# First layer's memory keys and values: split halves instead of unsplit full-precision products

### Which function is being tuned?

```python
def memory_cross_attention(x, mem, wq, wkv, wo):
    bsz, s_len, _ = x.shape
    q = (x @ wq).reshape(bsz, s_len, X_HEADS, X_HEAD_DIM)
    kv = (mem @ wkv).reshape(bsz, mem.shape[1], 2, X_HEADS, X_HEAD_DIM)
    k, v = kv[:, :, 0], kv[:, :, 1]
    s = jnp.einsum('bshd,bmhd->bhsm', q, k).astype(jnp.float32) * (X_HEAD_DIM ** -0.5)
    p = jax.nn.softmax(s, axis=-1).astype(v.dtype)
    o = jnp.einsum('bhsm,bmhd->bshd', p, v).reshape(bsz, s_len, D_MODEL)
    return o @ wo

def second_block(...):
    for layer in range(DEPTH):
        mix = even_mixer(...) if layer % 2 == 0 else odd_mixer(...)
        x = layer_norm(ALPHA * x + mix, ln1_g, ln1_b)
        x = layer_norm(ALPHA * x + memory_cross_attention(x, mem, xq, xkv, xo), ln2_g, ln2_b)
        x = layer_norm(ALPHA * x + grouped_moe(...), ln3_g, ln3_b)
    return x
```

### What does the change do?

The 16 `xkv` chunks of the first layer are split like all others, and TensorE takes three passes of halves instead of one float32 product. The memory is split too: ScalarE rounds `memT` into `memh0`, VectorE subtracts it into `meml0`, both after the first input group. The splits of the chunks are set between the steps of the window attention on ScalarE and VectorE. Raw buffers come free after VectorE's subtraction instead of after TensorE's use.

```diff
@@ -204,6 +204,8 @@
         at = nc.alloc_sbuf_tensor_at
         memh = at("memh", [P, KB, S], F32R, offset=proj_at)
         meml = at("meml", [P, KB, S], F32R, offset=proj_at + 4 * KB * S)
+        memh0 = at("memh0", [P, KB, S], F32R, offset=RB_at)
+        meml0 = at("meml0", [P, KB, S], F32R, offset=xn_at)
         xrh = at("xrh", [P, NT, D], F32R, offset=xn_at)
         xrl = at("xrl", [P, NT, D], F32R, offset=tl_at)
         pick = at("pick", [P, NT, SLOTS], F32R, offset=gain_at)
@@ -622,7 +624,7 @@
                     ):
                         sp.dma_start(dst, src, allow_slow_non_contiguous=True).then_inc(par2_in, 16)
                     for j in range(4):
-                        load2(w["xkv"], j * 512, 512, split=False)
+                        load2(w["xkv"], j * 512, 512)
                 else:
 
                     hold(sp, e_lo, NC)
@@ -1039,17 +1041,24 @@
                 if l == 0:
                     for j in range(4):
                         split_chunks(4 if j < 3 else 2, W0)
+                        if j == 3:
+                            split_chunks(2)
                         if j == 0:
                             act.wait_ge(rs_given, RSQ * DEPTH + 1)
                         evac(n + j, hid[:, :, j * W0:(j + 1) * W0], True)
                         if j == 0:
                             turn_rows(9, memT)
+                            act.wait_ge(xT_act, 40)
+                            act.wait_ge(xT_dve, 40)
+                            nc.scalar.activation(memh0[:], memT, ACT.Copy).then_inc(mem_split, 1)
                     gains(3 * l, A[f"l{l}_ln1_g_2"], A[f"l{l}_ln1_b_2"])
+                    split_chunks(1)
                     act.wait_ge(par2_in, 176)
                     nc.scalar.activation(rws[:, :, 0], rw, ACT.Copy).then_inc(rw_split, 1)
                     n += 4
                     act.wait_ge(ang_ready, 1)
                     nc.scalar.activation(red, red, ACT.Sin).then_inc(hid_act, 1)
+                    split_chunks(2)
                     act.wait_ge(group_out, n + CR)
                     nc.scalar.activation(hid[:, :, 768:1792], hid[:, :, 768:1792], ACT.Gelu_apprx_tanh).then_inc(hid_act, 1)
                 else:
@@ -1060,17 +1069,20 @@
                     n += 2
                 if l == 0:
 
-                    q += 16
-                    for j in range(2):
-                        evac_turned(n + j, kT, j)
+                    split_chunks(2)
+                    evac_turned(n, kT, 0)
+                    split_chunks(2)
+                    evac_turned(n + 1, kT, 1)
                     act.wait_ge(hid_turned, 1)
                     nc.scalar.activation(qT2.rearrange("p q t n -> p (q t n)"), PS[:, 4:6, :].rearrange("p b n -> p (b n)"), ACT.Copy)
                     nc.scalar.activation(kT2.rearrange("p g t n -> p (g t n)"), PS[:, 6, :], ACT.Copy).then_inc(swT_ready, 1)
+                    split_chunks(4)
                     act.wait_ge(ex_asked, 1)
                     nc.scalar.activation(Sc, Sc, ACT.Exp)
                     nc.scalar.activation(srow, srow, ACT.Exp).then_inc(ex_ready, 1)
-                    for j in range(2):
-                        evac(n + 2 + j, vM[:, :, j * 512:(j + 1) * 512])
+                    evac(n + 2, vM[:, :, 0:512])
+                    split_chunks(3)
+                    evac(n + 3, vM[:, :, 512:1024])
                     n += 4
                     for half in range(2):
                         act.wait_ge(pT_psum, half + 1)
@@ -1579,9 +1591,9 @@
 
                 split_chunks(4)
                 if k == 1:
-                    dve.wait_ge(mem_split, 1)
+                    dve.wait_ge(mem_split, 3)
                     TTop(meml[:], memT, memh[:].bitcast(F32), ALU.subtract).then_inc(mem_split, 1)
-                    dve.wait_ge(mem_split, 2)
+                    dve.wait_ge(mem_split, 4)
                 dve.wait_ge(group_done, n + 1 + CR)
                 xs = x[:, :, 0:512]
                 nc.vector.scalar_tensor_tensor(out=xs, in0=xs, scalar=ALPHA, in1=PS[:, 0:2, :], op0=ALU.mult, op1=ALU.add).then_inc(group_out, 1)
@@ -1611,8 +1623,12 @@
             def window_attention():
                 for j in range(4):
                     split_chunks(4 if j < 3 else 2, W0)
+                    if j == 3:
+                        split_chunks(2)
                     if j == 0:
                         turn_rows(9, memT)
+                        dve.wait_ge(mem_split, 1)
+                        TTop(meml0[:], memT, memh0[:].bitcast(F32), ALU.subtract).then_inc(mem_split, 1)
                     if j == 1:
                         dve.wait_ge(gain_in[0], 16)
                         rsqrt(RSQ * DEPTH)
@@ -2530,9 +2555,9 @@
                         turn_rows(9, mem, False)
                 n += 4 if l == 0 else 2
                 if l == 0:
-                    turned(9)
+                    pe.wait_ge(mem_split, 2)
                     for j in range(2):
-                        group_turned(n + j, False)
+                        group_turned(n + j, True, (memh0, meml0))
 
                     pe.wait_ge(rope_ready, 2)
                     for q in range(4):
@@ -2557,7 +2582,7 @@
                         last = nc.tensor.transpose(PS[:, 4 + g // 4, (g % 4) * P:(g % 4 + 1) * P], sgw[:, g], ident)
                     last.then_inc(hid_turned, 1)
                     for j in range(2):
-                        memory_values(n + 2 + j)
+                        group2(n + 2 + j, 512, (memh0, meml0))
                     n += 4
                     pe.wait_ge(sgT_ready, 1)
                     pe.wait_ge(vg_ready, 1)
@@ -2663,7 +2688,7 @@
                 last.then_inc(rt_psum, 1)
                 if l == 0:
 
-                    pe.wait_ge(mem_split, 2)
+                    pe.wait_ge(mem_split, 4)
                     pe.wait_ge(acc_free, 1)
                     group_turned(34, True, (memh, meml))
                     group_turned(35, True, (memh, meml))
```

### What does the profiler show before the change?

One profiled execution on the slowest core, in us unless ns is written; L12 is line 12 of the kernel. 1 busy time (PEld: TensorE's weight loads), 2 busy tenths in 40 slices (PEclk: granted clock), 3 DMA queues, 4 the chain that ended last, 5 costly groups with the idle time before them and its releaser, 6 DMA issues.

```text
span 2522.8 us, 38725 instructions
## 1 busy us (share of the span) xinstructions
PE 2392.3 (95%) x14259; PEld 1991.8 (79%) x14306; DVE 1666.9 (66%) x2105; ACT 1175.7 (47%) x1433; POOL 101.6 (4%) x82
## 2 busy tenths in 40 slices
PE   9999999999999999999998989999999989999997
PEld 8998887998899888799886768986555776976554
DVE  5666766666666676666643566668888457568887
ACT  5554423443654542344432334447675333447674
POOL 0000041000000013000000000000000000000000
PEclk9999999999999999999999999999999999999998
DMA  6667403566566730366562424568996532569995
GB/s 199 185 182 234 126 1 98 162 189 185 157 185 203 221 92 1 101 184 190 177 193 92 151 92 142 167 215 311 327 338 230 181 109 76 169 216 316 324 340 204
DMA packets 386970, 458.11 MB, mean 182 GB/s; under 512 B 18542, under 2 KB 273170, under 8 KB 386706
## 3 DMA queue, kind: packets, MB, share of 16 engines
q1 hardware_dynamic: 381824, 446.35, 55.5%
q10 hardware_dynamic: 5010, 9.98, 1.2%
HBM read 451.56 MB, written 1.05 MB: 179 GB/s over the span
## 4 chain that ended last, share of the span: by engine, by line
PE 51%; issue 36%; DVE 8%; ACT 2%; POOL 2%; DMA 1%; SPq 0%; DVEq 0%; ACTq 0%; POOLq 0%; PEldq 0%
PE PS L2121 4%; PE PS L2123 4%; PE PS L2122 4%; PE PS L2010 3%; PE PS L2012 3%; PE PS L2011 3%; PE PS L2222 2%; PE PS L2027 2%; PE PS L2224 2%; PE PS L2028 2%; PE PS L2223 2%; PE PS L2029 2%; PE PS L2141 1%; PE PS L2516 1%; DVE wlo L1846 1%
## 5 line engine op out<-in xcount | busy, mean ns | idle before, releaser
L1210 DVE TENSOR_TENSOR wlo<-raw,whi 128x1024 fp32r<-128x1024 f32 x336 | 409.8, 1223 | 294.6 <-ACT whi L754 291.7
L754 ACT ACTIVATE whi<-raw 128x1024 fp32r<-128x1024 f32 x336 | 353.6, 1055 | 355.7 <-PE PS L2012 288.0
L2010 PE MATMUL PS<-xTh,whi 128*128 128x256 f32 x1792 | 508.3, 284 | 6.1 <-DVE xTl L1177 4.1
L2011 PE MATMUL PS<-xTl,whi 128*128 128x256 f32 x1792 | 507.0, 283 | 0.0
L2012 PE MATMUL PS<-xTh,wlo 128*128 128x256 f32 x1792 | 507.0, 283 | 0.0
L2010 PEld LDWEIGHTS PS<-xTh,whi 128*128 128x128 f32 x1792 | 343.5, 192 | 12.5 <-DVE xTl L1177 5.1
L2011 PEld LDWEIGHTS PS<-xTl,whi 128*128 128x128 f32 x1792 | 343.5, 192 | 4.0
L2012 PEld LDWEIGHTS PS<-xTh,wlo 128*128 128x128 f32 x1792 | 343.5, 192 | 0.0
L1846 DVE TENSOR_TENSOR wlo<-raw,whi 128x1024 fp32r<-128x1024 f32 x188 | 221.9, 1220 | 26.9 <-ACT whi L801 26.5
L801 ACT ACTIVATE whi<-raw 128x1024 fp32r<-128x1024 f32 x188 | 190.4, 1052 | 34.6 <-DMA raw<-in_l_e_down_dram 12.1
L2222 PE MATMUL PS<-whi,xTh 128*128 128x416 f32 (+2 forms) x480 | 180.7, 376 | 16.0 <-DVE xTl L1177 5.6
(11 more groups left out here) (492 smaller groups left out, 4508.1 us busy)
## 6 DMA issues: line engine op xcount, KB each, us to landing
raw<-in_l_e_gate_dram SPq DMA_DIRECT2D x128, 512.0 KB, 5.1
raw<-in_l_e_up_dram SPq DMA_DIRECT2D x128, 512.0 KB, 6.0
raw<-in_l_e_down_dram SPq DMA_DIRECT2D x128, 512.0 KB, 4.7
raw<-in_ffn_w_gate_dram SPq DMA_DIRECT2D x88, 512.0 KB, 5.4
raw<-in_ffn_w_up_dram SPq DMA_DIRECT2D x88, 512.0 KB, 6.3
raw<-in_ffn_w_down_dram SPq DMA_DIRECT2D x88, 512.0 KB, 3.4
raw<-in_w_in_dram SPq DMA_DIRECT2D x64, 416.0 KB, 4.0
raw<-in_l_xkv_dram SPq DMA_DIRECT2D x32, 512.0 KB, 3.8
```

The lines of the kernel that those rows point to most:

```text
L754: nc.scalar.activation(whi[:, m if slot is None else slot], raw[:, m, j], ACT.Copy).then_inc(hi_done[m], 1)
L1210: nc.vector.tensor_tensor(wlo[:, w], raw[:, m, j], whi[:, w].bitcast(F32), ALU.subtract).then_inc(lo_done[m], 1)
L2010: mm(out_, whi[:, m, ks], xTh[:, k, :], start=(k == 0), stop=False)
L2011: mm(out_, whi[:, m, ks], xTl[:, k, :], start=False, stop=False)
```

### What were the times without the change?

| | us |
|---|---|
| median of 3 runs | 2526.55 (2523.8 to 2529.41) |
| profiled execution, its own time | 2524.61 |
| span of the profiled execution | 2522.8 |
| TensorE busy (matmul) | 2392.3 (95%) |
| VectorE busy | 1666.9 (66%) |
| ScalarE busy | 1175.7 (47%) |

### What was expected?

TensorE was taken to set the pace: a 10.0 us ceiling from cheaper key and value products, less waits of 2.3, 2.4 and 2.3, left 3.0 us less. That gave 2523.5 us, between 2515 and 2531.

### What happened to the run time?

New time over old: 1.0022, so close to no change.

The changed kernel takes 2530.55 us (median of 20 runs, 2523.39 to 2535.16); the kernel before took 2524.81 us beside it (20 runs, 2517.04 to 2535.56). The ratio is 1.0022, with a 95% interval of 1.0013 to 1.0031: 0.22% slower, where 2523.5 us and a gain were forecast. The profiled execution took 2529.99 us.

A forecast was written before the change was run, and what follows sets the result against it.

The forecast's parts named there:

- the keys' gain: First layer's memory keys on TensorE: three passes take 23.0 us, waits included, instead of 28.1 us unsplit; 5.1 us less.
- the wait for GpSimd: VectorE's chain feeding the gating: a 3.01 us wait ahead of the last key chunk, taken as partly within the 23.0 us.
- strongest rival: Splits stand behind attention work waiting for TensorE; keys end no earlier, values stall, clock falls: about 2532 us; slower, 0.20.
- The stall of the values: In the slower case, the value products wait for ScalarE's exponential; no size of its own.
- The late start: Ahead of the first key product: TensorE loses 2.3 us to splitting the first chunk and 2.3 us to splitting the memory.
- the first split: First key chunk: its products start 2.3 us after its transfer lands, after ScalarE's rounding (1.05) and VectorE's subtraction (1.22).
- The memory's split: Halving the memory on ScalarE and VectorE takes about 4.5 us, of which TensorE loses perhaps 2.3 us.
- The value chunks ahead of the scores: Two value chunks are split before VectorE may read the scores, which TensorE needs: 2.4 us lost.
- The values' gain: First layer's memory values on TensorE: 23.0 us, assumed as for the keys, instead of 27.9 us unsplit; 4.9 us less.
- a lower clock: In the slower case, idle time lowers TensorE's granted clock once more, helping bring about 2532 us; no size of its own.

### Why was the prediction wrong?

**The main cause.** The three-pass products need a low half of every weight chunk from VectorE, and VectorE makes it in its own program order, between steps of the window attention that themselves wait. What TensorE saves in products comes back as waits for these halves. With the 16 subtractions left out, and all else of the change kept, the kernel took 2520.3 us where the change took 2529.34 us beside it (0.9987 and 1.0026 of the kernel before). Counted from VectorE's first copy of the transposed memory, ScalarE's last eviction of the values came at 94.70 us there, at 102.94 in the changed kernel and at 99.57 in the kernel before. Even with the low halves for nothing, the time lay only about 3 us under the kernel before, with an interval that reaches no difference (0.9973 to 1.0001).

**The step that failed was the size of the keys' gain.** The prediction took the first layer's keys at 23.0 us with waits included, from the second layer's keys, a gain of 5.1 us. They took 29.57 us from the first product to the last eviction, where the unsplit products took 28.54. That one term is 6.1 us off, and the whole stage is off by 6.4 (forecast -3.0, measured +3.37). The second layer's keys were no fair model: there TensorE sat idle for 0.3 us in all, at a granted clock of 1.00, and its passes started 0.12 us apart, so 192 took 23 us. In the first layer the low halves of the last three of eight key chunks stand behind the gating's sums and passes, 1.22 us each, behind an activation on ScalarE and behind the wait for GpSimd (2.79 us). With that normalisation left out, and the waits moved behind the keys, the keys took 25.52 us and their last eviction came at 63.42 us after the copy instead of 67.69. Of the 2.5 us that still lie above 23.0, about 2 are the first 20 or so passes, which ran at a granted clock of 0.50, 0.21 us apart.

**A sentence that hid it** said of waits such as the one for GpSimd that they "are partly within the 23.0 us". The 23.0 us held next to none, and the prediction gave that wait no time of its own. Its strongest rival, with a chance of 0.20 for a slower kernel and a time of about 2532 us, had the cause: each split stands behind attention work that itself waits, so that the keys end no earlier. The stall of the values that the rival added did not come.

**The other terms held in size, one of them by luck.** The late start was put at 2.3 for the first split and 2.3 for the memory's, in all 4.6 us; the first key product came 4.27 us later. But 2.46 of it is the first split, and 1.81 is that the first key weights could be rounded only at 35.66 us after the copy, where the kernel before used them at 33.85. The memory's split has no share in that: with it moved into idle time the input groups ended 1.5 us earlier, and the first weights, the first key product (38.21) and the keys' end (67.71) stayed. The value chunks ahead of the scores were put at 2.4 and cost 2.17. The values' gain was put at 4.9 and was 4.10.

**The clock.** The prediction named a lower clock as part of the way to a loss. TensorE was idle for 4.70 us ahead of the keys, from 1303.0 to 1307.7, and the granted clock was 0.50 (1.2 GHz) from about 1305.5 to 1312.2. The Trainium skill, "TensorE: Matmul & The Clock Gate", section "What's actually happening", says that the low clock is the default and activity lifts it; the trace agrees, with 0.50 at the end of the idle stretch and 1.00 again behind the first key products. What the fall cost is not settled. With products of zeros in that idle time the clock stayed at 1.00 there, and the last key chunk started 1.55 us earlier; but then the clock fell within that chunk, and the keys ended at 67.66 us instead of 67.69 by coincidence. With only the values split, where no low half holds up the keys, a fall at their head made the first of their two groups 1.43 us longer. Later falls came and went between executions and were not tried by themselves: a second profile of the changed kernel had them in the last key chunk and among the scores, and a values' end 1.1 us later.

**What is left open.** The stage up to the values' end is 3.37 us longer in one profile of the change and 4.46 in another, and the time 5.7 us (interval 3.3 to 7.8). The rest was not found. Nor was it settled what the falls of the clock take, or why the first key weights land 1.8 to 1.9 us later after the copy than before, even where they are asked for as early (with the memory split later, at 26.26 us against 26.11).

### What carries over to other kernels?

Cheaper passes that need a prepared operand are priced by the engine that prepares it, at the place in its program where it does so. Write down for every chunk what stands ahead of it there and what that waits for, and not just its 1.2 us. A rate measured elsewhere in the kernel may be borrowed only if the helper's queue and the granted clock look the same there. And when a cause is taken away and the stage's end stays, follow the chain to that end before calling the cause worthless: here the clock's fall had only moved.

### What was not expected of the hardware?

- Loading two 512 KB chunks ahead of the eleven parameter loads moved the burst and did not shorten it: the third chunk was ready for ScalarE 11.9 us after it was asked for (issue at 1303.26, ScalarE's start at 1315.12; the first key chunk of the changed kernel took 8.6, 1296.70 to 1305.27), with the DMA share at 0.91 to 1.06 from 1304 to 1316.
- The 256-column passes start 0.12 us apart at a clock of 1.00. The Trainium skill, "TensorE: Matmul & The Clock Gate", section "Wait — 56ns, not 53.3ns?", gives columns over 2.4 GHz plus 2.5 ns, from which an estimate is 0.109 us; the 512-column passes (1349.82, 1350.05, 1350.28) are 0.23 apart, against an estimate of 0.216. The measurement decides, and what takes the rest was not tried.
- A wait of the same length was followed by two clocks: after 2.18 us of idle time ahead of the last key chunk the changed kernel ran that chunk at 1.00, and after 2.19 us the kernel with zero products ran most of it at 0.50 (1328.4 to 1331.8).
